# Delayed side outputs of an RWKV projection, an earlier input rounding, and a regrouped last norm

### What does this kernel compute?

```python
def _layernorm(x, g, b):
    mu = xf.mean(-1, keepdims=True)
    var = jnp.square(xf - mu).mean(-1, keepdims=True)
    return ((xf - mu) * lax.rsqrt(var + LN_EPS) * g + b).astype(x.dtype)
...
    xr, xw, xk, xv, xa, xg = (x + xx * mix[i] for i in range(6))
    r = xr @ w_rkv[0]
    k = xk @ w_rkv[1]
    v = xv @ w_rkv[2]
    w_log = -jax.nn.softplus(-(dw0 + jnp.tanh(xw @ dw1) @ dw2)) - 0.5
    decay = jnp.exp(-jnp.exp(w_log.astype(f32)))
    a = jax.nn.sigmoid(aw0 + (xa @ aw1) @ aw2)
    g = jax.nn.sigmoid(xg @ gw1) @ gw2
    kk = (k * kk_ka[0]).astype(f32).reshape(B, T, H, N)
    kk = kk / jnp.maximum(jnp.linalg.norm(kk, axis=-1, keepdims=True), 1e-12)
    k = k * (1 + (a - 1) * kk_ka[1])
```

### Which lines change?

Key sums, gate input, key scales, and decay and rate outputs each follow one projection later, on all three engines. The scaled keys, four groups, were made at n = 14 to 17 and are now made at n = 16, 17 and 18, with two groups at 18. The third input is rounded directly behind the copy of projection 15, ahead of the rate evictions of that step and of the rounding of projection 17's weights. In the last norm the pass that subtracts the mean and multiplies by the weight is done for all three tiles first, into a free weight slot; the pass that scales by the inverse deviation and adds the bias follows tile by tile.

```diff
--- before.py
+++ after.py
@@ -853,14 +853,14 @@
                     m.then_inc(S("rkv_mm"), 1)
                     if n == 7:
                         decay_and_rate()
-                    if n == 9:
+                    if n == 10:
                         key_sums()
-                    if n == 10:
+                    if n == 11:
                         gate_in()
-                    if n in (11, 12):
-                        key_scales(n - 11)
-                    if 13 <= n < 17:
-                        for c in (2 * (n - 13), 2 * (n - 13) + 1):
+                    if n in (12, 13):
+                        key_scales(n - 12)
+                    if 14 <= n < 18:
+                        for c in (2 * (n - 14), 2 * (n - 14) + 1):
                             decay_and_rate_out(c)
                     if n >= 20:
                         states_in(n - 20)
@@ -1732,30 +1732,37 @@
                     if k in (2, 3) and lv >= 4:
                         sample_out(2 * (k - 2) + lv - 4)
 
+            def rx_hi(i):
+
+                if i:
+                    act.wait_ge(S("rkv_mm"), 8 * i)
+                for k in range(NC):
+                    act.wait_ge(S("mix_ready"), after("mix_ready", 8 * i + k + 1))
+                    f(rx_part(i, 0, k), (T1, T2, T3)[i][:, k, :], ACT.Copy).then_inc(S("rx_hi"), 1)
+
+            rx_hi(0)
             for n in range(24):
                 i, c = n // 8, n % 8
-                if c == 0:
-                    if i:
-                        act.wait_ge(S("rkv_mm"), 8 * i)
-                    for k in range(NC):
-                        act.wait_ge(S("mix_ready"), after("mix_ready", 8 * i + k + 1))
-                        f(rx_part(i, 0, k), (T1, T2, T3)[i][:, k, :], ACT.Copy).then_inc(S("rx_hi"), 1)
+                if n == 8:
+                    rx_hi(1)
                 if n + 1 < 24:
                     rw_hi(n + 1)
                 act.wait_ge(S("rkv_mm"), n + 1)
                 copy((kT_, rT, VV)[i][:, c, :], bank(n % 4, T)).then_inc(S("rkv_ev"), 1)
+                if n == 15:
+                    rx_hi(2)
                 if n == 8:
                     act.wait_ge(S("lora_mm"), after("lora_mm", 1))
                     copy(ha, ps[64:128, 4, 0:T])
                     f(hw, ps[0:64, 4, 0:T], ACT.Tanh).then_inc(S("lora_ev"), 1)
-                if n == 9:
+                if n == 10:
                     act.wait_ge(S("kks_mm"), after("kks_mm", 1))
                     f(knorm, bank(5, T), ACT.Sqrt).then_inc(S("kks_ev"), 1)
-                if n == 10:
+                if n == 11:
                     act.wait_ge(S("gl_mm"), after("gl_mm", 1))
                     f(hg, bank(6, T), ACT.Sigmoid).then_inc(S("gl_ev"), 1)
-                if 13 <= n < 17:
-                    for c in (2 * (n - 13), 2 * (n - 13) + 1):
+                if 14 <= n < 18:
+                    for c in (2 * (n - 14), 2 * (n - 14) + 1):
                         rate_out(c)
                 if n >= 20:
                     states_in(n - 20)
@@ -2251,12 +2258,14 @@
                     mix(i, halves[hf])
                 if n in (8, 9):
                     squares(n - 8)
-                if n == 10:
+                if n == 11:
                     scales()
-                if n in (11, 12):
-                    directions(n - 11)
-                if 14 <= n < 18:
-                    scaled_keys(2 * (n - 14))
+                if n in (12, 13):
+                    directions(n - 12)
+                if 16 <= n < 19:
+                    scaled_keys(2 * (n - 16))
+                if n == 18:
+                    scaled_keys(6)
                 if n == 19:
                     dve.drain()
                     for c in range(NC):
@@ -2748,12 +2757,15 @@
                 wide_lo(1, 32, L_DO, k)
             experts(1, L_MOE1)
             dve.wait_ge(S("in_rest"), 80 + 64)
+            centred = slot(L_MOE1 + 6 * (PAIRS - 1))[:, 0:3 * D].rearrange("p (t n) -> p t n", t=3)
+            dve.drain()
+            for t in range(3):
+                n = TOK[t][1]
+                stt(centred[0:n, t, :], YT[0:n, t, :], lsum[1][0:n, t:t + 1], GB[0:n, 0, :], ALU.add, ALU.mult)
             for t in range(3):
                 n = TOK[t][1]
                 deviation(3, t)
-                stt(YT[0:n, t, :], YT[0:n, t, :], lsum[1][0:n, t:t + 1], GB[0:n, 0, :], ALU.add, ALU.mult)
-                dve.drain()
-                stt(YT[0:n, t, :], YT[0:n, t, :], lsum[4][0:n, t:t + 1], GB[0:n, 1, :], ALU.mult, ALU.add).then_inc(S("y_rows"), 1)
+                stt(YT[0:n, t, :], centred[0:n, t, :], lsum[4][0:n, t:t + 1], GB[0:n, 1, :], ALU.mult, ALU.add).then_inc(S("y_rows"), 1)
 
 
 _INS = ["x_prompt", "x_sample", "cache_k", "cache_v", "page_table", "state_wkv", "state_shift", "meta_tokens",
```

### What does the profiler show before the change?

The page is one execution under the profiler, slowest core; times in us unless marked ns, Lnnn a source line. Parts: engine busy times, 40 slices in busy tenths (PEclk is TensorE's granted clock), DMA queues, the critical chain, the costliest instruction groups (busy, mean ns, idle before and its releaser), DMA issues.

```text
span 1161.6 us, 23957 instructions
## 1 busy us (share of the span) xinstructions
PE 1047.2 (90%) x10421; PEld 735.0 (63%) x10422; DVE 532.9 (46%) x1043; ACT 360.8 (31%) x730; POOL 70.1 (6%) x101
## 2 busy tenths in 40 slices
PE   3989998899999699999998899999878699999994
PEld 3977997788867554545453799876556444454532
DVE  5856446656676631212123844474445612121225
ACT  3335524443442411011111634463334211111112
POOL 2002010011000000000000112101100000000000
PEclk9999979999999689999999899999979799999997
DMA  9512020013103969999999705453845199999992
GB/s 330 205 49 56 18 68 4 3 40 112 57 37 129 419 244 423 422 422 422 423 423 391 281 1 173 151 208 135 304 171 209 68 412 423 422 423 423 422 410 78
DMA packets 57069, 273.31 MB, mean 235 GB/s; under 512 B 5169, under 2 KB 5690, under 8 KB 32898
## 3 DMA queue, kind: packets, MB, share of 16 engines
q1 hardware_dynamic: 47136, 237.58, 51.0%
q0 software_dynamic: 9200, 33.83, 8.8%
q10 hardware_dynamic: 626, 0.32, 0.1%
HBM read 265.29 MB, written 6.46 MB: 234 GB/s over the span
## 4 chain that ended last, share of the span: by engine, by line
PE 76%; DVE 10%; DMA 6%; ACT 3%; issue 2%; DVEq 1%; SPq 0%; POOLq 0%; ACTq 0%; POOL 0%
PE ps L757 70%; DMA arena<-in_moe_w_up 5%; ACT arena L1597 1%; PE ps L898 1%; PE ps L1469 1%; DVE arena L2074 1%; DMA arena<-in_cache_k 1%; PE ps L1342 1%; DVE arena L2376 1%; PE ps L1177 1%; ACT arena L1600 1%; PE ps L1294 1%; DVE pwr_lo L2080 1%; DMA arena<-in_x_prompt 0%; DVE arena L2212 0%
## 5 line engine op out<-in xcount | busy, mean ns | idle before, releaser
L757 PE MATMUL ps<-arena 64*64 64x64 f32 (+11 forms) x7576 | 589.8, 318 | 41.0 <-DVE arena L2563 10.7
L757 PEld LDWEIGHTS ps<-arena 64*64 64x64 f32 (+4 forms) x7576 | 330.0, 139 | 277.8 <-issue 216.9
L1600 ACT COPY arena<-ps 128x512 f32<-128x512 f32 (+7 forms) x304 | 125.2, 432 | 311.1 <-PE ps L757 160.8
L2458 DVE TENSOR_TENSOR arena<-arena,ps 128x512 f32<-128x512 f32 x16 | 17.4, 1086 | 166.7 <-PE ps L757 166.7
L1597 ACT ACTIVATE arena<-ps,arena 128x256 f32<-128x256 f32 (+4 forms) x98 | 46.1, 502 | 126.7 <-PE ps L757 97.4
L2469 DVE SCALAR_TENSOR_TENSOR yy_lo<-ps,arena,yy_hi 128x512 fp32r<-128x512 f32 x32 | 22.7, 747 | 123.0 <-ACT yy_hi L1597 123.0
L1597 ACT ACTIVATE pw_hi<-arena 128x1024 fp32r<-128x1024 f32 x40 | 42.3, 1059 | 90.1 <-PE ps L757 90.1
L757 PE MATMUL ps<-px_hi,pw_hi 128*128 128x336 f32 x192 | 63.2, 329 | 2.2 <-DVE px_lo L2294 1.2
L757 PE MATMUL ps<-px_lo,pw_hi 128*128 128x336 f32 x192 | 61.5, 321 | 0.0
L757 PE MATMUL ps<-px_hi,pw_lo 128*128 128x336 f32 x192 | 61.3, 319 | 0.0
L1597 ACT ACTIVATE yy_hi<-ps,arena 128x512 fp32r<-128x512 f32 x32 | 20.5, 684 | 106.3 <-PE ps L757 106.3
(11 more groups left out here) (230 smaller groups left out, 1389.9 us busy)
## 6 DMA issues: line engine op xcount, KB each, us to landing
arena<-in_moe_w_gate SPq DMA_DIRECT2D x64, 1024.0 KB, 15.5
arena<-in_moe_w_up SPq DMA_DIRECT2D x64, 1024.0 KB, 18.5
arena<-in_moe_w_down SPq DMA_DIRECT2D x64, 1024.0 KB, 18.8
arena<-in_rwkv_w_rkv SPq DMA_DIRECT2D x6, 2048.0 KB, 19.4
arena<-in_w_kv_shared SPq DMA_DIRECT2D x4, 2048.0 KB, 19.7
arena<-in_cache_k POOLq DMA_DIRECT2D x16, 512.0 KB, 4.7
arena<-in_cache_v POOLq DMA_DIRECT2D x16, 512.0 KB, 6.2
arena<-in_rwkv_w_out SPq DMA_DIRECT2D x2, 2048.0 KB, 10.4
```

The costliest lines, as they stand in the source:

```text
L757: return pe.matmul(out, lhsT, rhs, start=start, stop=stop)
L1600: return act.copy(out, in_)
L2458: tt(HH.rearrange("p (k q) -> p q k", k=NF), HS.rearrange("p (q k) -> p q k", k=NF), bank(3).rearrange("p (q k) -> p q k", k=NF), ALU.mult ...
```

### What were the times without the change?

| what | us |
|---|---|
| median of 3 runs | 1162.0 (1160.7 to 1162.48) |
| profiled execution: its own time / its span | 1163.61 / 1161.6 |
| TensorE busy in matmuls / VectorE / ScalarE | 1047.2 (90%) / 532.9 (46%) / 360.8 (31%) |
| share of the chain that ended last: TensorE / VectorE / DMA / ScalarE | 76% / 10% / 6% / 3% |
| projection 12 with one spread of norms (copies out at 87.21 and 91.89) | 4.68 |
| projection 15 with two decay and rate outputs (copies out at 101.81 and 107.05) | 5.24 |
| starts of matmuls in projection 10: apart until 76.6 / after it | 0.28 / 0.15 |
| remainder of the weights of one projection on VectorE | 1.23 |
| one group of scaled keys on VectorE (121.12 to 123.70) | 2.58 |
| last pass of the last norm ends / last write issued | 1157.90 / 1158.30 |

### What happened to the run time?

New time over old: 0.9951, so close to no change.

| | us |
|---|---|
| before, median of 12 | 1162.68 |
| changed, median of 12 | 1156.01 |
| ratio, 95% interval | 0.9951, 0.9933 to 0.9970 |
| difference by the ratio | -5.7 (-7.8 to -3.5) |
| profiled execution of the changed kernel: span | 1156.4 (before 1161.6) |

The change makes the kernel faster by about half a per cent. Prediction 1155.8 us, measured 1156.0 us.

What follows compares the result with a forecast made beforehand. TensorE was taken to set the pace, losing time only where it waits. The terms 5.5 + 4.0 + 0.9 - 0.9 - 2.4 - 0.9 gave 6.2 us won, so 1155.8 us, range 1152.5 to 1160.0.

Steps and rivals of the forecast that it cites:

- Key sums asked for one projection later: Projections 9 and 10: the sums find their squares ready one step later, so 5.5 us of waiting and half pace are won.
- the strongest counter-case of the forecast: The squares wait only moves behind projection 10; 5.5 us not won, both later gaps cost 1.8 us; about 1163 to 1165.
- The loss of 5.9 us: Up to projection 10's end: 10.6 us taken against 4.7 at normal pace, some 2 of the loss from half-pace matmuls.
- the 0.4 us of waiting for the weight remainder of projection 11: VectorE makes this remainder (1.23 us) after the squares, so about 0.4 us of waiting is left.
- Third input rounded first, and the wait before projection 17 that follows from it: Projection 16 starts at once, 4.0 us won; ScalarE reaches projection 17's weights about 0.9 us too late.
- Given back at projection 20: Two groups of scaled keys in one VectorE step delay projection 20's remainder about 2.4 us; half pace afterwards adds 0.9.
- Last norm: At the end VectorE idles 1.18 us for the first square root; passes put there win 0.9 us.
- What is won or lost up to projection 20 reaches the end: The later stages follow TensorE, so the summed gain of 6.2 us should reach the kernel's end.
- the low clock is the price of the wait: TensorE matmuls after a gap run at half pace: some 2 us at projection 10, perhaps 1.8 at projection 20.
- Its half weight in the forecast: Half pace after the gap at projection 20 may cost 1.8 us, taken as half: 0.9.

### Why was the prediction right, and where its terms were off?

The kernel became faster by 5.7 us (ratio 0.9951, interval 0.9933 to 0.9970), and 6.2 were forecast. The main cause is that TensorE, which sets the pace in the projections, no longer waits for the squares of the keys. In the trace before, it stood still from 68.3 to 72.2 us and then ran at a granted clock of 0.75; in the changed kernel it runs from 37.6 to 100.6 us without a wait above half a microsecond, at 1.00. With only TensorE's key sums put back behind projection 9, the wait of 3.9 us and the low clock came back, and the kernel took 1160.3 us (ratio 0.9986, interval 0.9964 to 1.0009) instead of 1156.0.

- **Key sums asked for one projection later, 5.5 us forecast.** The traces show 5.3 us for projections 9 to 15. The squares were done at 72.41 us, just before TensorE reached the key sums at 72.56, so the wait did not merely move behind projection 10, as the strongest counter-case of the forecast had it. That the term fits so well is luck, since two errors cancel. The loss of 5.9 us was reckoned with 4.7 us for key sums and a projection, which is the table's time with a spread of the norms; the changed kernel needs 5.18 (72.66 to 77.84). And the 0.4 us of waiting for the weight remainder of projection 11 did not come, as the key sums run until 73.82 and the remainder was done at 73.55.
- **Third input rounded first, and the wait before projection 17 that follows from it, 4.0 - 0.9 = 3.1 us forecast.** The traces show 3.1; the wait before projection 17 was 0.68 us. But 1.5 of the 4.0 were the low clock of one execution (0.69 from 110.7 to 116.2 us). With the third input rounded late again, TensorE waited 2.4 us before projection 16 as it had before the change, and the clock stayed at 1.00 in the traced execution, so that projection 19 ended only 1.5 us later. That kernel took 1157.4 us (ratio 0.9962, interval 0.9941 to 0.9982), which does not settle how much of the term is won on the mean.
- **Given back at projection 20, 2.4 + 0.9 us forecast.** The wait came, 2.6 us for 2.4, since VectorE makes two groups of scaled keys ahead of the weight remainder that projection 20 needs. Projection 20 then took 5.48 us instead of 3.71, of which the low clock is 1.5 (the same projection took 3.95 behind the same wait at full clock). That makes 4.4 in all. With one group a step, and a short scan one step later with it, neither the wait nor the low clock was there, projection 20 ended 4.2 us earlier, and the kernel took 1149.0 us (ratio 0.9883, interval 0.9855 to 0.9912).
- **Last norm, 0.9 us forecast: mis-sized.** It won 1.6 us. About 1.1 come from VectorE's idle time before the first reciprocal, which was seen. The other 0.5 us were not: the three first passes, which no drain follows and which do not need each other, start 1.20 us apart, where a second pass started 1.37 us after its first before, behind a drain and working on its result. Which of the two costs the 0.17 us was not tested. With the old norm put back the end took 9.87 us again instead of 8.28.
- **What is won or lost up to projection 20 reaches the end, as forecast.** From there to the last row sum the two traces differ by 0.04 us (1015.36 and 1015.32), which is chance, as this stretch took 1011.4 to 1016.0 us in six traces. The timed runs show it: with the key sums put back projection 20 ended 6.1 us later and the median rose by 4.3 us, and with one group a step projection 20 ended 4.2 us earlier and the median fell by 7.0.

One step failed: that the low clock is the price of the wait. The same wait of 2.4 us before projection 16 was followed by 0.69 before the change and by 1.00 with the third input rounded late, and the same wait of 2.6 us before projection 20 by 0.69 in the changed kernel and by 1.00 in that run. Its half weight in the forecast was a guess. What decides it in a given execution stays open; no run here isolates it.

The forecast of 1155.8 us is nearer to the measured 1156.0 than its terms deserve. By the traces the terms were off by -0.2 (key sums), -1.1 (projection 20) and +0.7 us (norm), which cancel in part. It was counted from 1162.0 us, where the kernel before measured 1162.7 beside the changed one, and the measured difference is itself uncertain by some 2 us to either side.

### What carries over to other kernels?

Where the engine that sets the pace waits for a side product, compare when the product is ready with when it is asked for; moving the request one step later cost nothing here, as the work could stand in that order. Then look where the moved work lands on the other engines: two groups in one step, ahead of what the pacing engine needs next, cost 2.6 us of waiting and, in that trace, 1.5 us of low clock, and the trace with the groups spread was 4.2 us shorter up to there. At the end of a kernel, passes that don't need the last statistic belong into the wait for it: here that and the closer passes won 1.6 us.

### What did the runs show of the hardware?

The granted clock fell behind both waits of 3.9 us (to 0.75 and 0.64 on the mean of the following 6.7 and 7.9 us). Of six waits of 2.4 to 2.6 us it fell behind four, each in another execution (to 0.69 three times and to 0.72), and stayed at 1.00 behind the two of one execution. Behind the waits of 0.7 and 1.1 us of the changed kernel it stayed at 1.00. A fall behind a wait of 2.4 or 2.6 us cost 1.5 us (5.53 against 4.00, and 5.48 against 3.95 for the same projection). Matmul starts of 336 columns were 0.28 or 0.15 us apart, with nothing lasting in between. The Trainium skill, "TensorE: Matmul & The Clock Gate", Part 1, has two clock levels, 1.2 and 2.4 GHz, and calls the number of slow matmuls at the start of a kernel run-variable. The two distances agree with the two levels: 0.28 is 1.9 times 0.15.

The work from projection 20 to the last row sum, the same in all but one of the six traces (a short scan falls into it with one group of scaled keys a step), took between 1011.4 us (clock 0.97) and 1016.0 us (0.96), so a single span does not resolve a change of 2 us, while the stretches of a trace do.
